# A hybrid attention and mixture-of-experts layer on one core: sliding-window units by head pair instead of by group, two loads split, and filler transposes in three gaps

## The edit

Sliding-window units: a unit now has two heads of each of the two key groups, instead of four of one. The groups' queries and keys lie in partitions 0 to 63 and 64 to 127, so the score matmuls alternate between the row halves and write to two PSUM banks. Each unit is multiplied with the values by itself. Inverse sums: VectorE copies them widened by 64 into `rwide`, and TensorE transposes that four times, where it did eight matmuls against the identity. The loads of w_mk (two halves by columns) and w_in (three parts) get semaphores of their own, row block 3 of w_o too, and the projections multiply with it last. At three places TensorE transposes the identity into a free PSUM bank: 16 times ahead of the last tile's routing, 16 ahead of the last ranking and 40 behind the table of items. The diff, without the declarations of the semaphores:

```diff
@@ -92,7 +92,7 @@
     kind, j, h = u
-    return (kind == "m" and heads_in(j) > 1) or h % 2 == 1
+    return kind == "s" or heads_in(j) > 1 or h % 2 == 1
@@ -207,7 +207,7 @@
         probT = [at(f"probT{i}", [P, KC, P], off) for i, off in enumerate((166, 170, 180, 137))]
-        spread = at("spread", [P, 512], 125)
+        spread, rwide = at("spread", [P, 512], 125), at("rwide", [P, 2, 512], 200)
         pos_all = at("pos_all", [P, SEQ], 174, I32)
@@ -367,6 +367,10 @@
+        def of_unit(v, j, h):
+
+            return v[:, j % 2, :].rearrange("p (g i) -> p g i", g=SWA_KV)[:, :, 2 * h:2 * h + 2]
+
         def result_no(u):
@@ -394,7 +398,9 @@
             sp.dma_start(mem_sb[:, :, :], a["mem"].rearrange("(t p) d -> p t d", p=P)).then_inc(ld_mem, 16)
-            sp.dma_start(w_mk[:, :, :], ktile(a["w_mk"])).then_inc(ld_mk, 16)
+            for i in range(2):
+                cols = slice(i * 2 * MEM_DIM, (i + 1) * 2 * MEM_DIM)
+                sp.dma_start(w_mk[:, :, cols], ktile(a["w_mk"])[:, :, cols]).then_inc(ld_mk[i], 16)
             for j in range(2):
@@ -402,8 +408,8 @@
             kr = Q_LORA + KV_LORA
-            for dst, src, n in ((0, 0, kr), (C_QS, kr + ROPE, 640), (C_KR, kr, ROPE), (C_KR + ROPE, kr + ROPE + 640, P)):
-                sp.dma_start(w_in[:, :, dst:dst + n], w_src[:, :, src:src + n]).then_inc(ld_win, 16)
+            for part, dst, src, n in ((0, 0, 0, kr), (1, C_QS, kr + ROPE, 640), (2, C_KR, kr, ROPE), (2, C_KR + ROPE, kr + ROPE + 640, P)):
+                sp.dma_start(w_in[:, :, dst:dst + n], w_src[:, :, src:src + n]).then_inc(ld_win[part], 16)
             sp.dma_start(wuq[:, :, :, :], a["w_uq"].rearrange("(k p) (h n) -> p k h n", p=P, n=QK)).then_inc(ld_wup, 16)
@@ -452,7 +458,7 @@
                 if c < 4:
-                    sp.dma_start(w_o[c][:, :], a["w_o"][c * P:(c + 1) * P, :]).then_inc(ld_wo, 16)
+                    sp.dma_start(w_o[c][:, :], a["w_o"][c * P:(c + 1) * P, :]).then_inc(ld_wo3 if c == 3 else ld_wo, 16)
                     return
@@ -747,11 +753,10 @@
                     for i in range(GQ):
-                        p = prob[m % 3][:, i * BAND + lo:(i + 1) * BAND]
+                        p, head = prob[m % 3][:, i * BAND + lo:(i + 1) * BAND], i // 2 * GQ + 2 * h + i % 2
                         nc.scalar.activation(p, p, ACT.Exp, bias=neg_max[:, m % 4, i:i + 1],
-                                             accum_out=sums_s[:, j % 2, h * GQ + i:h * GQ + i + 1])
-                    nc.scalar.activation(sink_e[:, j % 2, h * GQ:(h + 1) * GQ], sink_d[:, j % 2, h * GQ:(h + 1) * GQ],
-                                         ACT.Exp).then_inc(p_ready, 1)
+                                             accum_out=sums_s[:, j % 2, head:head + 1])
+                    nc.scalar.activation(of_unit(sink_e, j, h), of_unit(sink_d, j, h), ACT.Exp).then_inc(p_ready, 1)
@@ -971,12 +976,15 @@
                 raw = psS[:, n % 2, :].rearrange("p (h w) -> p h w", w=256)[:, :, lo:BAND]
-                V.tensor_tensor(biased, raw, alibi[:, h * GQ:(h + 1) * GQ, lo:BAND], ALU.add).then_inc(s_free[n % 2], 1)
+                for g in range(SWA_KV):
+                    two = slice(2 * g, 2 * g + 2)
+                    ins = V.tensor_tensor(biased[:, two, :], raw[:, two, :], alibi[:, g * GQ + 2 * h:g * GQ + 2 * h + 2, lo:BAND], ALU.add)
+                ins.then_inc(s_free[n % 2], 1)
                 dve.wait_ge(s_free[n % 2], n // 2 + 1)
-                hs = slice(h * GQ, (h + 1) * GQ)
+                largest = rmax[:, 0:GQ].rearrange("p (g i) -> p g i", g=SWA_KV)
                 settle(V.tensor_reduce(rmax[:, 0:GQ], biased, X, ALU.max))
-                settle(V.tensor_tensor(rmax[:, 0:GQ], rmax[:, 0:GQ], sink[:, j % 2, hs], ALU.max))
-                settle(V.tensor_tensor(sink_d[:, j % 2, hs], sink[:, j % 2, hs], rmax[:, 0:GQ], ALU.subtract))
+                settle(V.tensor_tensor(largest, largest, of_unit(sink, j, h), ALU.max))
+                V.tensor_tensor(of_unit(sink_d, j, h), of_unit(sink, j, h), largest, ALU.subtract)
                 V.tensor_scalar(neg_max[:, m % 4, :], rmax[:, 0:GQ], -1.0, None, ALU.mult).then_inc(mx_ready, 1)
@@ -993,15 +1001,18 @@
                 kind, j, h = u
-                r = rinv[:, result_no(u) % 2, :]
+                wide = rwide[:, result_no(u) % 2, :].rearrange("p (i b n) -> p i b n", i=4, b=2)
                 if kind == "m":
...
                     dve.wait_ge(s_free[n % 2], n // 2 + 1)
-                    V.reciprocal(r, sums_m[:, j % 2, :]).then_inc(rinv_ready, 1)
+                    settle(V.reciprocal(rinv[:, 0, :], sums_m[:, j % 2, :]))
+                    by_pair = rinv[:, 0, :].rearrange("p (i b) -> p i b", b=2)
                 else:
                     dve.wait_ge(p_ready, 2 * j + 2)
-                    settle(V.tensor_tensor(r, sums_s[:, j % 2, :], sink_e[:, j % 2, :], ALU.add))
-                    V.reciprocal(r, r).then_inc(rinv_ready, 1)
+                    settle(V.tensor_tensor(rinv[:, 0, :], sums_s[:, j % 2, :], sink_e[:, j % 2, :], ALU.add))
+                    settle(V.reciprocal(rinv[:, 0, :], rinv[:, 0, :]))
+                    by_pair = rinv[:, 0, :].rearrange("p (b i) -> p i b", b=2)
+                V.tensor_copy(wide, by_pair.unsqueeze(3).to_broadcast([P, 4, 2, MLA_V])).then_inc(rinv_ready, 1)
@@ -1310,10 +1321,10 @@
                     transposes(("mem", t, c), [mem_sb[:, t, (4 * c + i) * P:(4 * c + i + 1) * P] for i in range(4)])
-            pe.wait_ge(ld_mk, 16)
             for b in range(2):
...
             for i in range(2):
+                pe.wait_ge(ld_mk[i], 16)
                 for hh in range(2):
@@ -1358,11 +1369,13 @@
                     pe.wait_ge(t_free[n % 2], n // 2 + 1)
-                if hf == 0:
-                    pe.wait_ge(ld_win, 64)
                 cols = slice(hf * HALF, (hf + 1) * HALF)
...
                     i = hf * 8 + c
+                    if i == 0:
+                        pe.wait_ge(ld_win[0], 16)
+                    if i == 3:
+                        pe.wait_ge(ld_win[1], 16)
                     if i < 4:
@@ -1374,6 +1387,8 @@
                         spread_rms(c - 6)
+                if hf == 0:
+                    pe.wait_ge(ld_win[2], 32)
                 for j in range(4 * hf, 4 * hf + 4):
@@ -1426,10 +1441,11 @@
                     lo = CHUNK if j == 0 else 0
-                    rows_ = slice(h * SWA_DIM, (h + 1) * SWA_DIM)
-                    for i in range(GQ):
-                        ins = mm(ps[:, i * 256 + lo:i * 256 + BAND], qs[rows_, i, tok], ks[rows_, j * P - CHUNK + lo:(j + 1) * P],
-                                 start=True, stop=True)
+                    for i in range(2):
+                        for g in range(SWA_KV):
+                            rows_, at_ = slice(g * SWA_DIM, (g + 1) * SWA_DIM), (2 * g + i) * 256
+                            ins = mm(ps[:, at_ + lo:at_ + BAND], qs[rows_, 2 * h + i, tok], ks[rows_, j * P - CHUNK + lo:(j + 1) * P],
+                                     start=True, stop=True)
                 ins.then_inc(s_full, 1)
@@ -1464,10 +1480,10 @@
                 m = N_SOFT[u]
-                for v in (u,) if kind == "m" and heads_in(j) > 1 else (SOFTMAXED[m - 1], u):
+                for v in (u,) if kind == "s" or heads_in(j) > 1 else (SOFTMAXED[m - 1], u):
                     for c in range(chunks_of(v)):
                         evacuated((v, c))
-                if h <= 1 and (j or kind == "m"):
+                if (h == 0 or (h == 1 and kind == "m")) and (j or kind == "m"):
                     pe.wait_ge(y_ready, result_no(u))
@@ -1484,11 +1500,11 @@
                     dims = [slice(ROPE + g * SWA_DIM, ROPE + (g + 1) * SWA_DIM) for g in range(SWA_KV)]
-                    out = [r.rearrange("p (k n) -> p k n", n=P) for r in results]
+                    out = [r.rearrange("p (k n) -> p k n", n=P)[:, 2 * h:2 * h + 2, :] for r in results]
                     for g in range(SWA_KV):
-                        ins = mm(out[g], krvs[:, j, dims[g]], probT[(m - 1 + g) % 4][:, 0:4, :], start=True, stop=(j == 0))
+                        ins = mm(out[g], krvs[:, j, dims[g]], probT[m % 4][:, 2 * g:2 * g + 2, :], start=True, stop=(j == 0))
                     for g in range(SWA_KV if j else 0):
-                        ins = mm(out[g], krvs[CHUNK:P, j - 1, dims[g]], probT[(m - 1 + g) % 4][CHUNK:P, 4:8, :], start=False, stop=True)
+                        ins = mm(out[g], krvs[CHUNK:P, j - 1, dims[g]], probT[m % 4][CHUNK:P, 4 + 2 * g:6 + 2 * g, :], start=False, stop=True)
                 ins.then_inc(pv_full, 1)
@@ -1497,12 +1513,8 @@
                 pe.wait_ge(rinv_ready, result_no(u) + 1)
-                r = rinv[:, result_no(u) % 2, :]
                 for i in range(4):
-                    for b in range(2):
-                        g = 2 * i + b if kind == "m" else b * GQ + i
```

(29 more changed lines are left out.)

## What the kernel has to compute

```python
def swa_sink_attention(q, k, v, sinks):        # SWA_HEADS = 8, SWA_KV_HEADS = 2, so G = 4; head dim 64
    B, S, _ = q.shape
    NC, G, BAND = S // CHUNK, SWA_HEADS // SWA_KV_HEADS, WINDOW_CHUNKS * CHUNK      # CHUNK = 64, BAND = 128
    qc = q.reshape(B, NC, CHUNK, SWA_KV_HEADS, G, SWA_HEAD_DIM)
    kb, vb = band(kc), band(vc)                # this chunk and the one before it
    s = jnp.einsum('bcqkgd,bcskd->bckgqs', qc, kb) * (SWA_HEAD_DIM ** -0.5)
    s = s - slopes[:, :, None, None] * dist
    s = jnp.where(key_exists, s, -jnp.inf)
    p = jax.nn.softmax(jnp.concatenate([s, sink], axis=-1), axis=-1)[..., :-1]
    return jnp.einsum('bckgqs,bcskd->bcqkgd', p, vb).reshape(B, S, SWA_HEADS * SWA_HEAD_DIM)

def hybrid_mixer(h, ...):
    c_q, c_kv, k_rope, q_s, k_s, v_s = split(h @ w_in)
    y_mla = mla_attention(c_q, c_kv, k_rope, positions, g_q, w_uq, g_kv, w_ukv)
    y_swa = swa_sink_attention(q_s, k_s, v_s, sinks)
    return jnp.concatenate([y_mla, y_swa], axis=-1) @ w_o

h = LN1(alpha*h + hybrid_mixer(h))
h = LN2(alpha*h + memory_cross_attention(h))   # q from h @ w_mq; k, v from mem @ w_mk, mem @ w_mv; then w_mo
h = LN3(alpha*h + hierarchical_moe(h))         # top-1 group, top-2 experts in it, 32 experts of width 512
```

## The kernel as it stood

| stretch, us | what runs there | TensorE busy, us | VectorE busy, us | ScalarE busy, us | granted clock |
|---|---|---|---|---|---|
| whole span | | 1282.8 (87%) | 497.2 | 306.9 | 0.93 |
| 226 to 458 | attention, but for its first units | 223.9 of 232 | 144.3 | 119.9 | 1.00 |
| 744 to 752 | projections and routing of the last tiles | 6.8 of 8 | 4.8 | 2.3 | 0.74 |
| 752 to 760 | the same | 6.0 of 8 | 3.4 | 0.8 | 0.50 |
| 760 to 768 | the same | 8.0 of 8 | 2.7 | 0.0 | 0.69 |
| 768 to 776 | the same | 6.3 of 8 | 6.1 | 2.0 | 0.95 |
| 776 to 784 | routing of the last tile | 5.7 of 8 | 4.3 | 0.7 | 0.50 |
| 784 to 792 | ranking, the table of items | 4.0 of 8 | 6.1 | 0.4 | 0.50 |
| 792 to 800 | the first gather | 2.0 of 8 | 0.4 | 2.2 | 0.50 |
| 800 to 808 | the first item | 7.7 of 8 | 0.0 | 0.3 | 0.63 |

### Profiler output for the unedited kernel

How to read it: one execution, slowest core, us unless ns; L and a number is a source line. 1 busy time by engine, 2 the same in 40 slices (tenths; PEclk the granted TensorE clock), 3 DMA queues, 4 the chain that set the end, 5 groups by cost and what they waited for, 6 DMA issues and landing times.

```text
span 1475.3 us, 21806 instructions
## 1 busy us (share of the span) xinstructions
PE 1282.8 (87%) x7660; PEld 724.7 (49%) x7661; DVE 497.2 (34%) x1006; ACT 306.9 (21%) x747; POOL 168.7 (11%) x200
## 2 busy tenths in 40 slices
PE   7999999999998999999986989979967667879935
PEld 5455557677765566666854433333323232334312
DVE  4450037666662243444543321112111101101217
ACT  1111136544451111111211111101101011111102
POOL 1140000000000000000002011101101101101006
PEclk9999999999999999999975989989988879989968
DMA  9601040000035000000356689989989989989464
GB/s 361 200 14 58 0 81 1 1 1 2 1 101 186 0 15 29 29 29 29 128 226 231 236 326 397 407 325 390 407 316 407 405 343 395 378 337 399 171 256 178
DMA packets 88599, 287.58 MB, mean 195 GB/s; under 512 B 16256, under 2 KB 18688, under 8 KB 87424
## 3 DMA queue, kind: packets, MB, share of 16 engines
q1 hardware_dynamic: 78512, 267.35, 47.7%
q0 software_dynamic: 9504, 16.80, 3.1%
q10 hardware_dynamic: 432, 1.11, 0.2%
HBM read 271.34 MB, written 29.88 MB: 204 GB/s over the span
## 4 chain that ended last, share of the span: by engine, by line
PE 80%; issue 10%; DVE 5%; DMA 2%; ACT 1%; POOL 0%; POOLq 0%; DVEq 0%; SPq 0%
PE psS L1699 13%; PE psS L1535 11%; PE psS L1371 8%; PE psS L1760 6%; PE psS L1678 6%; PE psS L1426 4%; PE psM L1617 4%; PE psT L1457 3%; PE psS L1743 2%; PE psT L1661 2%; PE psS L1691 2%; PE psM L1483 2%; PE psS L1413 2%; PE psT L1301 2%; PE psN L1504 1%
## 5 line engine op out<-in xcount | busy, mean ns | idle before, releaser
L1699 PE MATMUL psS<-w_gu,xgT 128*64 128x512 f32 x832 | 195.6, 625 | 28.5 <-issue 28.5
L1699 PEld LDWEIGHTS psS<-w_gu,xgT 128*64 128x64 f32 x832 | 61.1, 144 | 147.5 <-issue 147.5
L562 POOL TENSOR_TENSOR rstd<-var,neghalf 128x1 f32<-128x1 f32 x32 | 40.7, 1272 | 673.2 <-DVE var L897 645.3
L1535 PE MATMUL psS<-w_o,yT 128*128 128x512 f32 x256 | 113.8, 600 | 3.4 <-DMA w_o<-in_w_o 3.4
L1371 PE MATMUL psS<-hT,w_in_sb 128*128 128x512 f32 x256 | 112.7, 601 | 1.5 <-ACT hT L682 1.5
L1678 PE MATMUL psS<-w_gu,xgT 128*32 128x256 f32 x1152 | 82.0, 440 | 24.3 <-issue 24.3
L1760 PE MATMUL psS<-w_dn,actT 128*64 128x512 f32 x416 | 95.0, 599 | 0.0
L1371 PEld LDWEIGHTS psS<-hT,w_in_sb 128*128 128x128 f32 x256 | 49.2, 194 | 62.4 <-issue 60.4
L1535 PEld LDWEIGHTS psS<-w_o,yT 128*128 128x128 f32 x256 | 48.4, 193 | 60.2 <-issue 60.1
L1426 PE MATMUL psS<-kcat,qcat 128*128 128x512 f32 (+3 forms) x192 | 71.6, 499 | 0.0
L1678 PEld LDWEIGHTS psS<-w_gu,xgT 128*32 128x32 f32 x1152 | 41.1, 125 | 58.4 <-issue 42.9
(11 more groups left out here) (302 smaller groups left out, 1763.3 us busy)
## 6 DMA issues: line engine op xcount, KB each, us to landing
w_gu<-in_w_gate_up SPq DMA_DIRECT2D x66, 2048.0 KB, 21.1
w_dn<-in_w_down SPq DMA_DIRECT2D x33, 2048.0 KB, 12.7
h_scratch<-hring SPq DMA_DIRECT2D x16, 512.0 KB, 3.6
pair<-expert_rows_scratch SPq DMA_DIRECT2D x8, 1024.0 KB, 11.8
hring<-h_scratch SPq DMA_DIRECT2D x12, 512.0 KB, 3.8
hring<-in_x SPq DMA_DIRECT2D x8, 512.0 KB, 8.2
w_in_sb<-in_w_in SPq DMA_DIRECT2D x1, 2560.0 KB, 20.6
w_mk_sb<-in_w_mk SPq DMA_DIRECT2D x1, 2048.0 KB, 13.0
```

Source lines behind the costliest of these rows:

```text
L562: nc.gpsimd.tensor_tensor(rstd[:, n:n + 1], var[:, n:n + 1], neghalf[:, 0:1], ALU.pow).then_inc(rstd_ready, 1)
L1535: ins = mm(bank(4 + c), stationary(k), weights(k, slice(c * 512, (c + 1) * 512)), start=(k == 0), stop=(k == steps - 1))
L1699: ins = mm(bank(2 + c)[c * HALF_P:(c + 1) * HALF_P, :], xgT[s][:, k, 0:HALF_P], w_gu[w][:, k, c * 512:(c + 1) * 512], start=(k == 0), stop ...
```

## Expected

Ahead of the experts TensorE was taken to bound the kernel, as long as VectorE and ScalarE keep up. Attention 13, loads 2.7 + 2.5 and clock 6 summed to 24 us, so 1450 us, range 1439 to 1464.

## Measured

Change in run time: +0.36%.

The kernel now took 1477.81 us, against 1472.77 us for the kernel before (medians of 20 runs each): a ratio of 1.0036 with a 95% interval of 1.0021 to 1.0051. It is slower, if by little. Its profiled execution was one of its fastest, 1474.0 us with a span of 1472.2 us, so ends are compared here by medians, and the trace is used for what happens on the way.

What follows compares the result with a forecast made beforehand.

Steps and rivals of the forecast that it cites:

- Items are pulled by buffers that TensorE frees, so I expect the shift to reach the end.: Experts' stage: time won ahead of it was to arrive whole at the end, all 24 us of the sum.
- Attention, 13 us forecast: Attention: overlapping score matmuls and cheaper spreading give 19.5 us; 13 kept, against VectorE's wide copies and split bias adds.
- The row halves overlap: Sliding-window score matmuls: 128 records (24 us) alternating between row halves should overlap in pairs, some 11 us.
- 8.5 forecast: Spreading of inverse sums in attention: four transposes at 0.14 us per result replace 17.5 us of records, taking off 8.5 us.
- the forecast 0.7: Attention: a wide VectorE copy for each of 16 results, about 0.7 us each, counted against the gain.
- Loads, 5.2 us forecast: TensorE's waits for w_mk (4.3 us) and w_o (3.4 us) shrink by 2.7 and 2.5 us through earlier usable parts.
- Clock, 6 us forecast: Last routing group to first experts' item: filler transposes keep the clock up, 1.6 + 0.9 + 3.0 + about 1.5, less some 1 us.

## Looking back

### Why the prediction was wrong

The prediction was 1450 us, from 24 us of gains in front of the experts that would all reach the end; measured were 1477.8 us, 5.0 us above the kernel before.

**The main cause.** The change made TensorE's instruction stream ahead of the experts 120 instructions shorter, and the code of the experts' loop, untouched itself, came to another place in the stretches of 256 instructions in which the stream is brought in. The place of the loop's start in such a stretch went from 224 to 104. The stage of the experts, counted from the weight loads of item 3 (the first that wait for a buffer freed by an item) to the end, then took 679.4 us instead of 655.6 by the medians: 23.8 us given back, against 18.8 us won. With a branch of 120 instructions that is never taken, put at the start of the stream so that the loop lies where it lay before, the changed kernel took 1461.2 us instead of 1477.8, and was faster than the kernel before (ratio 0.9895, 0.9837 to 0.9953). The kernel before with nothing but such a branch, of 136 instructions, took 1494.9 us against 1476.6; with one of 256 instructions it took 1474.2 us. Within the profiled executions the stage was 658.1 us before, 673.8 us in the changed kernel and 659.4 us in the changed kernel with the code moved back: of its 14.4 us over the last, about 9.4 us are waits of TensorE that end in "issue" (118.7 against 109.3 us) and about 5.1 us are longer busy time (522.8 against 517.7 us). About 18 us, or 14 within one execution, are thus the place's doing; the few that remain are spoken of at the end.

**The step that failed: "Items are pulled by buffers that TensorE frees, so I expect the shift to reach the end."** It took the stage as a thing whose length can't change as none of its lines does, and left the waits inside it as they were. They changed. Here is one item of the kernel after, in TensorE's timeline:

```profile
877.63 0.43 PE L1753 MATMUL psM<-ident,act 64*128 64x64 f32 x4
882.45 9.89 PE L1725 MATMUL psS<-w_gu,xgT 128*64 128x512 f32 x32 [4.39 <-issue]
```

and the same item in the changed kernel with the code moved back:

```profile
878.68 0.41 PE L1759 MATMUL psM<-ident,act 64*128 64x64 f32 x4
880.25 7.09 PE L1731 MATMUL psS<-w_gu,xgT 128*64 128x512 f32 x32 [1.16 <-issue]
```

Its weights were asked for at the same point of both (SyncE's timelines, the kernel after first):

```profile
862.52 1.24 SPq L482 DMA_DIRECT2D w_gu<-in_w_gate_up  x2
```

```profile
863.59 1.10 SPq L483 DMA_DIRECT2D w_gu<-in_w_gate_up  x2
```

In the one the first matmul follows 19.9 us after the issue, in the other 16.7 us. It isn't the weights that it waited for: their first half, with which the matmuls begin, was in place some 14.3 us after its issue in both, at 876.87 and 877.84 us. The wait also has a price behind it, in TensorE's clock. Busy time by stretch (us, then busy us and instructions of each engine, granted clock, share of the DMA engines, GB/s), the kernel after and then the one moved back:

```profile
878.00:882.00 4.00, 0.06 (x1) 0.00 (x0) 1.38 (x2) 0.64 (x2) 1.01 (x1) 0.91 1.03 403
882.00:886.00 4.00, 3.55 (x10) 1.11 (x12) 0.00 (x0) 0.00 (x0) 0.00 (x0) 0.50 1.02 399
```

```profile
878.00:882.00 4.00, 2.84 (x18) 1.10 (x16) 1.38 (x2) 0.64 (x2) 1.02 (x3) 1.00 1.01 394
882.00:886.00 4.00, 4.00 (x22) 1.47 (x20) 0.00 (x0) 0.00 (x0) 0.53 (x1) 1.00 1.02 385
```

After the wait the clock is 0.50, and the item's 32 records take 9.89 us instead of 7.09. The next w_down is asked for at 899.02 us in the kernel after and at 894.01 us in the one moved back, which had been 1.1 us behind it: 6 us lost in one item, about 3.2 of wait and 2.8 of clock. The loads behind it start later by as much, since the items free the buffers: the lead over the kernel before falls here from 17.1 to 11.2 us. Later it falls to 2.7 us at item 16 and rises again, to 9.8 us at item 27.

What the wait is for isn't named by the rows above: "issue" says that nothing the profile shows was waited for. But the trace also records the branches in TensorE's stream, by which it skips the kinds of item that don't apply. One of them, just ahead of those matmuls, held the stream for 2.41 us in the kernel after, and for 0.22 us in the one moved back (lines of kernel.py, the same branch; durations in ns, start in us):

```profile
L1711 PEldq COMPARE_BRANCH  x1: 2414/2414/2414, 879.5 to 879.5; - x1
```

```profile
L1717 PEldq COMPARE_BRANCH  x1: 217/217/217, 879.5 to 879.5; - x1
```

In the first a packet of 16.4 KB on the instruction queue started at 879.49 us, just as the stream came to the branch, and took 1.11 us; in the other such packets started at 875.82 and 882.08 us. The second of those met a later branch, which was held for 1.41 us, but the matmuls issued ahead of it kept TensorE busy to 887.3 us, and nothing was lost. So the place of the code decides where a hold falls, ahead of an idle engine or behind queued work: all branches of the stage together took 167.0 us in the kernel after and 170.9 us in the one moved back. And all 32 branches of the kernel after that lasted over 1 us from 780 us on ended 1.35 to 1.52 us behind the end of a packet on that queue; of its 425 branches under 0.3 us in that time 16 lie 1.3 to 1.6 us behind one. That the long holds wait for instructions is thus read from the traces. No run changes the arrival of instructions alone. The DMA engines, over which they come, were busy with weights all the time at that point (a share of 1.01 to 1.03).

The Trainium skill, "Runtime: NRT & Kernel Launch", Instruction fetch mechanics, says that each engine's instruction memory is refilled in blocks of 16 KiB, 256 instructions, that crossing a boundary is mostly hidden, and that a taken branch to a target outside the pages at hand has to wait until that page is fetched. The traces agree with the block, by the packets, and with the waits at branches, by the 2.41 us above; the 18 us of a mere move by 136 instructions are not hidden.

**Attention, 13 us forecast.** It gave 4.0 us: from its first query matmul to its last matmul 250.2 us before, 246.2 us after. The mechanisms were right. The row halves overlap (21.9 to 12.9 us) and the spreading fell by 7.9 us (8.5 forecast). Two things were mis-sized or missed: multiplying each unit by itself made the products with the values 3.8 us dearer, which the prediction didn't have, and TensorE's waits ahead of the transposes rose by 4.8 us (7.7 to 12.5), with some 2 us more ahead of the products with the values, for evacuations of VectorE and ScalarE. VectorE's wide copies cost 6.8 us, 0.43 us each and not the forecast 0.7, but the units that shed TensorE time are ones in which VectorE has no time to spare: in two neighbouring ones, from 301.1 to 307.7 us of the changed kernel, it worked without a pause over 0.05 us, and TensorE waited 1.74 us for one of its evacuations. The sum of these is about 6 us; the other 2 us aren't assigned.

**Loads, 5.2 us forecast.** w_mk: the wait fell from 4.3 to 1.9 us; 1.1 us of it were left at the first projection matmul, and 2.8 us stood at the start of attention. w_o: from 3.4 to 1.1 us, as forecast within 0.2 us.

**Clock, 6 us forecast.** In the changed kernel this was about right: between the same kernel with and without its 72 filler transposes of the identity, item 3's loads lie 7.4 us apart (798.4 and 805.9 us). But it depends on what stands in front. In the kernel before, the same fillers brought nothing: item 3's loads went out at 817.14 us instead of 817.23. VectorE did write the table of items 3.2 us sooner (its last instruction on it ended at 788.34 instead of 791.54 us), but another path then ended last. The rows of the last tile, stored at 774.25 us behind 4 MB of experts' weights, landed at 790.10 us, and only then did GpSimd clear the buffers of the gather:

```profile
790.24 1.84 POOL L593 MEMSET xg<- 128x1024 f32 x2 [17.41 <-DMA h_scratch<-hring]
```

The first gather went out at 793.43 us, where it went out at 792.99 without the fillers, and with TensorE idle until its rows were there the first item took 16.4 us of matmul time against 16.75. The forecast took TensorE for the only engine on this path. The lead up to the experts was thus 18.8 us of the forecast 24.

**What stays open.** With the code at place 224 the stage took 654 to 656 us behind the old code ahead of the experts (the old front) and 662 to 664 us behind the new one, by the medians. Part of these 6 to 11 us comes from the measure, which sets a median against the loads of one execution: the kernel before took 1472.8 to 1476.6 us in the sessions, its loads lay between 815.4 and 820.4 us when only code that is never carried out was added, and within one execution the stages at 224 are 656.1 and 658.1 us behind the old front, 659.4 and 661.0 us behind the new. The 1 to 5 us that are left aren't explained. And why 104 puts the holds in worse places than 224 was followed through one item only: which boundary falls on which jump wasn't tried.

### What to carry to other kernels

Where a kernel's last stage runs long code with jumps while weights keep the DMA engines busy, as here (a mean share of 0.85 to 0.88 over the stage), a gain or a loss elsewhere is measured together with the place that the code of that stage falls on. Stages without such a stream weren't tried. Before a change is judged, compare the length of the stage whose lines didn't change; if it differs, move the code by instructions that are never carried out and measure again, and treat the place as a thing to be tuned by itself. A wait that ends in "issue", with a half clock behind it, is where to look, and then the time that the branches just ahead of it took.

### What the runs showed of the hardware

- Instructions that are never carried out changed the time by 18 us in one kernel (1476.6 to 1494.9 us for 136 of them) and by 17 us in another (1477.8 to 1461.2 us for 120, in different sessions); 256 of them changed nothing that could be measured (1476.6 and 1474.2 us).
- A branch in TensorE's stream mostly took 0.07 to 0.22 us, but those over 1 us (32 in the experts' stage of the changed kernel) each ended 1.35 to 1.52 us behind the end of a 16.4 KB packet on the instruction queue. The one that closes the experts' loop took 7.0 to 7.8 us in each of its five long rounds with the loop at 224, and 4.4 to 6.9 us at 104, where the stage is longer all the same.
- Increments of a semaphore aren't free on TensorE: with 120 of them at the start of the stream its first transpose began at 19.25 us instead of 6.11, and the first reload of weights went out 10.4 us later. With 136 of them in the kernel before it was 21.70 us: 16 more took 2.45 us, some 0.15 us each.
- f32 matmuls over 64 rows that alternate between the two row halves and write to two PSUM banks overlap: 112 records of 192 columns took 12.9 instead of 21.9 us of TensorE time, at 0.35 and 0.34 us each.
- What fillers bring is a matter of what stands around them: 72 transposes moved the first reload by 7.4 us in one kernel and by 0.1 us in the other, where a store queued behind weights held up the gather.
